# The last tile of a weight pair as two halves by seven products, in three feed-forward blocks of an eight-core decoder trunk

## The chip, the cores and the metric

One Trainium2 chip, one program on all 8 cores, one sequence of 2048 tokens and 16 single-token samples on each core (2064 columns). The metric is the device time in microseconds of the slowest core. TensorE is called PE below, VectorE DVE, ScalarE ACT, GpSimd POOL.

## The reference, cut to what matters

Two layers, each a feed-forward block (FFN), a token mixer and another FFN, so four FFNs, each of the form

```python
def swiglu(x, w_gate, w_up, w_down):
    return (jax.nn.silu(x @ w_gate) * (x @ w_up)) @ w_down
# per layer: x = x + 0.5 * swiglu(rms_norm(x, g1), ...); x = x + mixer(rms_norm(x, g)); x = x + 0.5 * swiglu(rms_norm(x, g2), ...)
```

with D_MODEL = 1024, D_FF = 2816, so gate and up are 1024 x 2816 and down is 2816 x 1024.

## The kernel before, in words

The activations lie transposed: 8 chunks of 128 channels by 2064 columns, in 5 tiles, four of 412 columns and the last (tile 4) of 416. In the code the four FFNs are f = 0 to 3, so FFNs 2 to 4 are f = 1 to 3. The 22 blocks of 128 hidden channels, j, are worked off in groups of 6, 8 and 8; after each group its part of the down projection is added onto x. Weights of gate and up come in units of two blocks (j even and j + 1), 1024 x 256.

There are two ways to compute gate and up for a weight unit. The plain way (`products`) takes one j and one tile: 8 matmuls for gate, 8 for up, each 128 x 128 weights by 412 or 416 columns; then ACT writes silu of the gate (`gate`, L1378) and DVE multiplies by the up (L1525). The other way (`seven_products`) takes a 2 x 2 block product, two blocks j by two column tiles, with 7 block products in place of 8 (Strassen in Winograd's form). A pair of tiles p is (0, 1) or (2, 3), and `HALVES` is tile 4 cut into two halves of 208 columns. One such step is 14 products of 4 matmuls, 56 in all, in this order (g is gate, u is up): g1 g2 u1 u2 g6 g5 u6 g7 u5 u7 g4 g3 u4 u3. ACT copies partial results out of PSUM (L1389, 6 per step) and makes 4 silus (L1403); DVE adds 6 times in PSUM (L1600) and multiplies 4 times (L1610).

The seven products need sums of four weight quarters, made by POOL (`weight_sums`, L1854 to L1858, four instructions for a unit, 4 places of which one comes free when the unit's last product is done), and sums of the columns of x, made by DVE once for each FFN and pair (`x_sums`, L1548, four instructions: number 3, 1, 2, 4). They are put aside in a list and taken out one at a time at `spare`: behind the first multiply, behind the second, behind the third and behind the fourth of a step of a full pair, with the one behind the first and the third left out in a step of `HALVES`. Product 6 needs column sum 2, product 5 sum 1, product 7 sum 3, product 4 sum 4; sum 1 is written over x's own columns, so it waits for the last plain product that reads them.

Every engine follows one order written out by the program (`Order.whole`), each in its own queue. ACT's order in a step is: copy of g1, copy of u1, silu of the quarter (0, 0), which waits for DVE's sum of g, copy of g6, copy of u6, copy of g7 and so on. PE's g7 waits for the copy of g6.

In FFNs 2 to 4 the first unit (j = 0) is plain for all tiles. For the second unit (j = 2) the order is: pair 0 by seven products; tile 4 plain, for j = 2 and for j = 3; pair 1 by seven products. The column sums of tile 4 are put aside behind the plain tile and are taken out in pair 1's step. The third unit (j = 4, the last of the group) is pair 0, halves, pair 1. Where neither case holds, a unit is pair 0, pair 1, halves. `release` marks the step in which POOL is told to make the sums of the next units; behind the unit, `pair_done` lets POOL refill its two weight slots by DMA.

Of the kernel before, what the change touches and what calls it, by code (L numbers as in the profile page):

```python
# [26 lines left out]
NT = len(TILES)  # L27
# [62 lines left out]
HALVES = NPAIR  # L90
# [52 lines left out]
class Waits:  # L143
# [5 lines left out]
    def new(self, *marks):  # L149
        out = []  # L150
        for mark in marks:
            if mark is None:
                continue
            sig, value, place = mark
            if self.covered.get(sig.by, 0) < place:
                self.covered[sig.by] = place
                out.append((sig.handle, value))
        return out
# [7 lines left out]
def weight_units():  # L166
    def ffn(f):
        for j0, n in FFN_GROUPS:
            for j in range(j0, j0 + n, 2):
                yield f, "gate", j  # L170
                yield f, "up", j
            for mp in range(4):
                yield f, "down", j0, mp

    yield from ffn(0)
    for cp in range(4):
        yield "pw1", "a", cp
        yield "pw1", "g", cp
    for mp in range(4):
        yield "pw2", mp  # L180
    yield from ffn(1)
    yield from ffn(2)
    for cp in range(4):
        for kind in "chb":
            yield "bin", kind, cp
    for mp in range(4):
        yield "bout", mp
    yield from ffn(3)
# [5 lines left out]
class Order:  # L194
# [156 lines left out]
        return j < (6 if f == 0 else 2)  # L351

    def plain_last_tile(self, f, j):
        return j < (6 if f == 0 else 4)

    def last_read(self, unit):
        f, kind, j = unit[:3]
# [108 lines left out]
    def ffn(self, f, hold=3):  # L466
        rate = 4 if f == 1 else 2
        self.start_sums(f)
        for gi, (j0, n) in enumerate(FFN_GROUPS):
            last = gi == len(FFN_GROUPS) - 1  # L470
            if f == 0 and gi == 0:
                yield from self.first_group()
            for j in range(j0, j0 + n, 2):
                if f == 0 and gi == 0:
                    continue
                if j == 0:
                    yield from self.next_sums()
                    yield from self.next_sums()
                    for it, (jj, ti) in enumerate(FIRST_ORDER):
                        item = yield from self.products(f, jj, ti)  # L480
                        yield from self.gate(item)
                        yield from self.pump(rate if it < hold else max(rate, 3), hold=it < hold)
                        if it == 3:
                            self.x_sums(f, 0, 0, (3, 1, 2, 4))
                        yield from self.spare(1)
                    yield from self.pair_done(f, j + 1, ("products", f, j + 1, NT - 1))
                    yield from self.next_sums()
                    self.x_sums(f, 0, 1, (3, 1, 2, 4))
                    continue
                turn = not last and j + 2 == j0 + n  # L490
                yield from self.seven_products(f, j, 0)
                if turn:
                    self.h_sums(f, gi, 0)
                elif j > 2:
                    yield from self.seven_products(f, j, 1)
                if j == 2:
                    for jj in range(2):
                        item = yield from self.products(f, j + jj, NT - 1)
                        yield from self.gate(item)
                        yield from self.spare(2)  # L500
                    self.x_sums(f, 0, HALVES, (3, 1, 2, 4))
                else:
                    yield from self.seven_products(f, j, HALVES, release=not turn)
                if j == 2 or turn:
                    yield from self.seven_products(f, j, 1, release=not turn)
                yield from self.pair_done(f, j, ("seven", (f, "up", j), self.last_read((f, "up", j)), 3))
                if turn:
                    self.h_sums(f, gi, 1)
            if not last:
                def last_tile(ms, n=1):  # L510
                    for m in ms:
                        yield "down", f, gi, m, NT - 1, self.bank()
                        yield from self.spare(n)

                yield from last_tile(range(4))
                yield from self.spare(8)
                for _ in range(2):
                    yield from self.next_sums(("h", f, gi))
                for mp in range(4):
                    if f == 0 and gi == 0 and mp in (1, 2):  # L520
                        self.x_sums(0, 0, mp - 1, (3, 1))
                    yield from self.seven_downs(f, gi, mp)
                    if mp < 2:
                        yield "refill", (f, "down", j0, mp), ("seven", (f, "down", j0, mp), 1, 4)
                    if mp < 3:
                        yield from self.next_sums()
                self.x_sums(f, gi + 1, 0, (2, 4))
                yield from last_tile(range(4, 6))
                yield "refill", (f, "down", j0, 2), ("down", f, gi, 5, NT - 1)
                yield from last_tile(range(6, 8))  # L530
                yield "refill", (f, "down", j0, 3), ("down", f, gi, 7, NT - 1)
                self.x_sums(f, gi + 1, 1, (2, 4))
                yield from self.next_sums(("x", f, gi + 1))
                if f == 0 and gi == 0:
                    self.x_sums(0, 0, HALVES, (3, 1, 2, 4))
            else:
                if f == 0:
                    yield ("taps_load",)
                yield from self.tiled_final_stage("down", FFN_FIRST_UPDATE[f] + gi, (f, gi))
                for mp in range(4):  # L540
                    yield "refill", (f, "down", j0, mp), ("down", f, gi, KC - 1, NT - 1)
# [186 lines left out]
def emit(nc, signals):  # L728
# [762 lines left out]
    def vector(e):  # L1491
# [6 lines left out]
        for what, *a in Order().whole():  # L1498
# [22 lines left out]
            elif what == "gate":  # L1521
                f, j, ti, bg, bu, s = a
                t0, w = TILES[ti]
                jj = j - max(j0 for j0, _ in FFN_GROUPS if j0 <= j)
                e.tensor_tensor(out=HB[:, jj, t0:t0 + w], in0=ST[:, s, 0:w], in1=psum[:, bu, 0:w], op=ALU.mult)._wait_ge(  # L1525
                    *must(silued.at(f, j, ti))).then_inc(*gated.up(f, j, ti))
            elif what == "x_sum":
                f, gi, p, i = a
# [5 lines left out]
                    for x in new(states_out.at("nbs")):  # L1534
                        e.wait_ge(*x)
                if i == 1:
                    last_plain = (f, 5 if f == 0 else 3, NT - 1) if p == HALVES else (f, 5 if f == 0 else 1, 2 * p + 1)
                    for x in new(produced.at(*last_plain), x_summed.at(f, 0, p, 3)):
                        e.wait_ge(*x)
                if gi > 0:  # L1540
# [8 lines left out]
            elif what == "h_sum":  # L1549
                f, gi, p, i = a  # L1550
# [19 lines left out]
            elif what == "down_add":  # L1570
                unit, gi, mp, p, (ba, bb, bc), part = a
                f = unit[0]
# [29 lines left out]
            elif what in ("quarter", "quarter_gate"):  # L1602
                m, n, bg, bu, s, f, j, p = a
                ti = 2 * p + n
                w = pair_width(p)
                jj = j + m - max(j0 for j0, _ in FFN_GROUPS if j0 <= j)
# [5 lines left out]
            elif what == "down":  # L1612
                f, gi, m, ti, b = a
# [331 lines left out]
    with nc.Block() as block:  # L1945
        block.tensor(tensor)
        block.scalar(scalar)
        block.vector(vector)
        block.gpsimd(gpsimd)
        block.sync(sync)  # L1950
# [100 lines left out]
```

## Time and profile before

| | |
|---|---|
| median of the 3 runs shown | 2554.0 us (2258.16, 2554.0, 2564.58) |
| the profiled execution, its own time | 2201.98 us |
| its span, slowest core (core 2) | 2200.4 us |
| spans of all 8 cores | 2198.6 to 2200.4 us |
| PE busy | 2165.8 us, 98% of the span |
| DVE, POOL, ACT busy | 66%, 43%, 41% |

The profiled execution ran at a granted TensorE clock of 0.996 to 0.999 of full speed on every core. Busy time of an engine is no cost by itself; what counts is the time at which PE stands or does more than it must.

### The profile page before, as it was taken

What the parts mean: (1) busy time and instruction counts of PE and PEld (TensorE: products, weight loads), DVE (VectorE), ACT (ScalarE), POOL (GpSimd) and SP (SyncE); (2) the same over time, 40 slices, a digit from 0 to 9 for tenths busy, and PEclk for the clock granted to TensorE, in tenths of its full rate; (3) what the DMA queues carried; (4) which work ended last, traced back from release to release, by engine and by line L of the source; (5) the groups of instructions that cost most, each with busy time, mean ns of one, the idle gap of its engine ahead of it and who ended that gap; (6) DMA issues with size and microseconds to landing.
All of it is one profiled execution on the core that took longest, in us unless ns stands there. A gap on an engine that the chain in (4) does not pass through costs nothing.

```text
span 2200.4 us, 36902 instructions; the slowest of 8 cores (2198.6 to 2200.4 us)
## 1 busy us (share of the span) xinstructions
PE 2165.8 (98%) x14194; PEld 1272.6 (58%) x14194; DVE 1452.3 (66%) x2615; ACT 892.5 (41%) x1836; POOL 938.3 (43%) x884
## 2 busy tenths in 40 slices
PE   7999999999999999999999999999999999999998
PEld 3556656555545556656555565565555555565664
DVE  3486765664588786766577757666655768667656
ACT  4414325442477425325444252354322343351544
POOL 2355343430477545244363544326100564535525
PEclk9999999999999999999999999999999999999999
DMA  9243324347500433333333334331433243333234
GB/s 213 32 58 39 46 32 49 48 67 170 98 2 12 57 47 41 50 39 39 39 39 40 47 39 58 39 39 20 61 39 32 30 53 48 45 39 44 34 39 154
DMA packets 189279, 116.65 MB, mean 53 GB/s; under 512 B 12336, under 2 KB 186576, under 8 KB 189104
## 3 DMA queue, kind: packets, MB, share of 16 engines
q0 software_dynamic: 170048, 90.66, 32.1%
q1 hardware_dynamic: 18512, 22.78, 3.5%
q8 instruction: 112, 1.84, 0.4%
q10 hardware_dynamic: 544, 0.85, 0.1%
q14 instruction: 63, 0.52, 0.1%
HBM read 183.29 MB, written 14.88 MB: 90 GB/s over the span
## 4 chain that ended last, share of the span: by engine, by line
PE 93%; DVE 3%; issue 1%; ACT 1%; DMA 1%; POOL 0%; DVEq 0%; POOLq 0%
PE ps L1065 90%; PE ps L1221 2%; DMA arena<-xT 1%; DVE ps L1600 1%; DVE arena L1518 1%; DVE arena L1583 1%; DVE arena L1569 0%; PE ps L1240 0%; DVE arena L1610 0%; DVE arena L1548 0%; ACT arena L1389 0%; POOL arena L1812 0%; ACT arena L1403 0%; POOL arena L1868 0%; DVE arena L1513 0%
## 5 line engine op out<-in xcount | busy, mean ns | idle before, releaser
L1065 PE MATMUL ps<-arena 128*128 128x412 bf16 (+2 forms) x12855 | 2081.9, 325 | 10.3 <-ACT arena L1389 3.2
L1065 PEld LDWEIGHTS ps<-arena 128*128 128x128 bf16 x12855 | 1230.9, 97 | 861.3 <-DVE arena L1518 7.1
L1600 DVE TENSOR_TENSOR ps<-arena,ps 128x412 f32<-128x412 f32 (+1 forms) x666 | 345.1, 523 | 293.1 <-ACT arena L1389 230.1
L1389 ACT ACTIVATE arena<-ps 128x412 f32<-128x412 f32 (+1 forms) x666 | 305.2, 459 | 399.8 <-PE ps L1065 399.3
L1812 POOL TENSOR_TENSOR arena<-arena 128x412 f32<-128x412 f32 (+3 forms) x222 | 236.3, 1064 | 167.2 <-ACT arena L1324 153.2
L1854 POOL TENSOR_TENSOR arena<-arena 128x512 bf16<-128x512 bf16 (+1 forms) x108 | 121.3, 1123 | 362.4 <-PE ps L1065 234.7
L1403 ACT ACTIVATE arena<-ps 128x412 f32<-128x412 f32 (+1 forms) x444 | 191.5, 460 | 154.9 <-DVE ps L1600 154.4
L1610 DVE TENSOR_TENSOR arena<-arena,ps 128x412 bf16<-128x412 f32 (+1 forms) x444 | 228.6, 515 | 36.5 <-DVE ps L1600 1.9
L1583 DVE SCALAR_TENSOR_TENSOR arena<-ps,arena 128x412 f32<-128x412 f32 x384 | 212.9, 586 | 48.3 <-PE ps L1065 28.8
L1518 DVE SCALAR_TENSOR_TENSOR arena<-arena,ps 128x412 bf16<-128x412 f32 (+2 forms) x270 | 164.6, 638 | 72.4 <-ACT ps L1353 72.3
L1324 ACT ACTIVATE arena<-arena 128x412 f32<-128x412 f32 (+1 forms) x254 | 135.8, 545 | 176.7 <-DVE arena L1624 116.1
L1624 DVE SCALAR_TENSOR_TENSOR arena<-ps,arena 128x412 f32<-128x412 f32 (+1 forms) x223 | 130.0, 586 | 59.9 <-PE ps L1065 59.6
L1776 POOL DMA_DIRECT2D arena<-ffn_w_gate x43 | 38.9, 905 | 280.1 <-PE ps L1065 278.1
L1858 POOL TENSOR_TENSOR arena<-arena 128x512 bf16<-128x512 bf16 (+1 forms) x108 | 127.0, 1176 | 8.5
L1856 POOL TENSOR_TENSOR arena<-arena 128x512 bf16<-128x512 bf16 (+1 forms) x108 | 126.0, 1167 | 0.0
L1394 ACT ACTIVATE ps<-ps 128x412 f32<-128x412 f32 x64 | 31.9, 498 | 224.6 <-PE ps L1065 224.2
L1855 POOL TENSOR_TENSOR arena<-arena 128x512 bf16<-128x512 bf16 (+1 forms) x108 | 122.6, 1135 | 0.0
L1548 DVE TENSOR_TENSOR arena<-arena 128x1648 bf16<-128x1648 bf16 (+1 forms) x76 | 86.7, 1141 | 0.0
L1776 POOL DMA_DIRECT2D arena<-ffn_w_down x48 | 42.2, 882 | 94.9 <-PE ps L1065 94.9
L1525 DVE TENSOR_TENSOR arena<-arena,ps 128x412 bf16<-128x412 f32 (+1 forms) x66 | 38.0, 581 | 64.2 <-ACT arena L1378 64.0
L1378 ACT ACTIVATE arena<-ps 128x412 f32<-128x412 f32 (+1 forms) x66 | 33.7, 513 | 97.0 <-PE ps L1065 94.6
L1221 PE MATMUL ps<-arena 128*32 128x512 bf16 x1088 | 65.5, 380 | 1.8 <-issue 1.8
(95 smaller groups left out, 773.6 us busy)
## 6 DMA issues: line engine op xcount, KB each, us to landing
arena<-ffn_w_gate POOLq DMA_DIRECT2D x43, 512.0 KB, 7.8
arena<-ffn_w_up POOLq DMA_DIRECT2D x43, 512.0 KB, 9.4
arena<-ffn_w_down POOLq DMA_DIRECT2D x32, 512.0 KB, 8.9
yT<-arena SPq DMA_DIRECT2D x16, 412.0 KB, 3.4
arena<-ffn_w_down POOLq DMA_DIRECT2D x16, 384.0 KB, 7.3
arena<-a_w_pw POOLq DMA_DIRECT2D x12, 512.0 KB, 13.3
arena<-b_w_in POOLq DMA_DIRECT2D x12, 512.0 KB, 8.7
vb<-arena SPq DMA_DIRECT2D x8, 512.0 KB, 6.0
```

Source lines behind the costliest of these rows:

```text
L1065: mm = e.matmul(psum[:, b, 0:w], lhs, rhs, start=(k == 0 and not onto), stop=(k == len(terms) - 1), skip_group_check=onto)
L1324: e.activation(out=ring[:, 1 + i % nr, 0:w], in_=X[:, m, t0:t0 + w], func=AF.Square)._wait_ge(*must(x_of_norm(n, ti, m))).then_inc(*square ...
L1389: e.activation(out=SQF[:, row, 0:w], in_=psum[:, ba, 0:w], func=AF.Copy)._wait_ge(*must(sevened.at((f, kind, j), p, i))).then_inc(*copied. ...
L1403: e.activation(out=ST[:, s, 0:w], in_=psum[:, bg, 0:w], func=AF.Silu)._wait_ge(*must(ready)).then_inc(*silued.up(f, j + m, ti))
L1518: e.scalar_tensor_tensor(out=dst[:, c, t0:t0 + w], in0=X[:, c, t0:t0 + w], scalar=ccol(NORM_GAIN[n] + c), in1=root_of(n, ti, bank), op0=AL ...
L1583: e.scalar_tensor_tensor(out=X[:, m, t0:t0 + TW], in0=psum[:, b, 0:TW], scalar=0.5, in1=X[:, m, t0:t0 + TW], op0=ALU.mult, op1=ALU.add)._w ...
L1600: e.tensor_tensor(out=psum[:, out, 0:w], in0=SQF[:, row, 0:w], in1=psum[:, other, 0:w], op=ALU.add)._wait_ge(*must(ready)).then_inc(*quart ...
L1610: e.tensor_tensor(out=HB[:, jj, pair_of_tiles(p)[n]], in0=ST[:, s, 0:w], in1=psum[:, bu, 0:w], op=ALU.mult)._wait_ge(*must(silued.at(f, j ...
L1624: e.scalar_tensor_tensor(out=X[:, m, t0:t0 + w], in0=psum[:, b, 0:w], scalar=0.5, in1=X[:, m, t0:t0 + w], op0=ALU.mult, op1=ALU.add)._wait_ge(
L1812: e.tensor_tensor(out=out[:, 0:w], in0=other[:, 0:w], in1=mine[:, 0:w], op=ALU.add).then_inc(*added.up(n, ti, m))
L1856: e.tensor_tensor(out=s1, in0=s0, in1=a11, op=ALU.subtract)._wait_ge(*must(weight_summed.at(unit, 0))).then_inc(*weight_summed.up(unit, 1))
L1858: e.tensor_tensor(out=s3, in0=a12, in1=s1, op=ALU.subtract)._wait_ge(*must(weight_summed.at(unit, 1))).then_inc(*weight_summed.up(unit, 3))
```

## The change: tile 4 of the second unit by seven products

In FFNs 2 to 4 the second unit (j = 2) now runs pair 0, pair 1, halves, as the units further on do. The column sums of tile 4 are put aside ahead of pair 1's step and are again taken out in it. Their sum 1 now waits for tile 4 of j = 1 in place of j = 3. The last step that reads the unit's weights and weight sums, and the step in which the next sums are asked of POOL, is now that of the halves.

```diff
     def plain_last_tile(self, f, j):
-        return j < (6 if f == 0 else 4)
+        return self.plain_pair(f, j)
...
                 yield from self.seven_products(f, j, 0)
                 if turn:
                     self.h_sums(f, gi, 0)
-                elif j > 2:
+                else:
+                    if j == 2:
+                        self.x_sums(f, 0, HALVES, (3, 1, 2, 4))
                     yield from self.seven_products(f, j, 1)
-                if j == 2:
-                    for jj in range(2):
-                        item = yield from self.products(f, j + jj, NT - 1)
-                        yield from self.gate(item)
-                        yield from self.spare(2)
-                    self.x_sums(f, 0, HALVES, (3, 1, 2, 4))
-                else:
-                    yield from self.seven_products(f, j, HALVES, release=not turn)
-                if j == 2 or turn:
-                    yield from self.seven_products(f, j, 1, release=not turn)
+                yield from self.seven_products(f, j, HALVES, release=not turn)
+                if turn:
+                    yield from self.seven_products(f, j, 1)
...
-                    last_plain = (f, 5 if f == 0 else 3, NT - 1) if p == HALVES else (f, 5 if f == 0 else 1, 2 * p + 1)
+                    last_plain = (f, 5 if f == 0 else 1, NT - 1) if p == HALVES else (f, 5 if f == 0 else 1, 2 * p + 1)
```

## Rows read from the trace of the kernel before

**Rows 1.** Spans and clock by core (two of eight) and by die.
```profile
core 2: 2200.4 us, clock 0.999
core 3: 2199.3 us, clock 0.996
...
die 0 (median of its cores): 2199.0 us, clock 0.998
die 1 (median of its cores): 2199.4 us, clock 0.998
```

**Rows 2.** The page, chain that ended last: shares by engine.
```profile
PE 93%; DVE 3%; issue 1%; ACT 1%; DMA 1%; POOL 0%; DVEq 0%; POOLq 0%
```

**Rows 3.** Busy time by stretch, FFN 2, second unit and the two steps behind it.
```profile
core 2: us, PE busy (x) PEld busy (x) DVE busy (x) ACT busy (x) POOL busy (x), PEclk, DMA share, GB/s
731.67:741.44 9.77, 9.77 (x57) 5.44 (x56) 7.23 (x9) 4.82 (x10) 8.96 (x8) 1.00 0.64 82
741.44:747.07 5.63, 5.63 (x33) 3.12 (x32) 5.47 (x8) 1.03 (x2) 3.89 (x3) 1.00 0.00 0
747.07:756.85 9.78, 9.78 (x58) 5.45 (x57) 5.39 (x9) 4.81 (x10) 1.03 (x2) 1.00 0.01 2
756.85:767.37 10.52, 9.94 (x57) 5.37 (x56) 8.12 (x15) 4.83 (x11) 4.75 (x5) 1.00 0.57 73
767.37:772.36 4.99, 4.99 (x57) 4.93 (x56) 3.48 (x10) 3.05 (x10) 0.00 (x0) 1.00 0.05 8
```

**Rows 4.** Chain of work in time: where PE starts again in FFNs 2, 3, 4.
```profile
762.47 17.05 PE ps L1065 x124
...
1182.59 17.06 PE ps L1065 x124
...
1827.18 17.05 PE ps L1065 x124
```

**Rows 5.** DVE's timeline in FFN 2, pair 1's step and the next.
```profile
751.26 0.58 DVE L1548 TENSOR_TENSOR arena<-arena 128x832 bf16<-128x832 bf16 x1
...
756.00 1.18 DVE L1548 TENSOR_TENSOR arena<-arena 128x832 bf16<-128x832 bf16 x1
...
760.88 1.08 DVE L1600 TENSOR_TENSOR ps<-arena,ps 128x412 f32<-128x412 f32 x2
```

**Rows 6.** POOL's timeline in FFN 2 (weight sums, then the refill).
```profile
734.09 1.18 POOL L1854 TENSOR_TENSOR arena<-arena 128x512 bf16<-128x512 bf16 x1
...
743.57 1.83 POOL L1858 TENSOR_TENSOR arena<-arena 128x512 bf16<-128x512 bf16 x1
755.82 0.91 POOL L1854 TENSOR_TENSOR arena<-arena 128x384 bf16<-128x384 bf16 x1 [10.42 <-PE ps L1065]
...
759.99 1.69 POOL L1776 DMA_DIRECT2D arena<-ffn_w_down  x2
```

**Rows 7.** The chain of work in time, FFN 2, ahead of PE's start.
```profile
760.96 0.51 DVE ps L1600
761.48 0.02 issue
761.50 0.51 ACT arena L1403
762.01 0.41 ACT arena L1389
```

**Rows 8.** DVE's timeline in FFN 2 from pair 0's step on.
```profile
735.85 2.52 DVE L1548 TENSOR_TENSOR arena<-arena 128x1648 bf16<-128x1648 bf16 x1
...
740.60 1.89 DVE L1548 TENSOR_TENSOR arena<-arena 128x1648 bf16<-128x1648 bf16 x1
...
743.39 1.00 DVE L1548 TENSOR_TENSOR arena<-arena 128x1648 bf16<-128x1648 bf16 x1
...
745.50 1.01 DVE L1548 TENSOR_TENSOR arena<-arena 128x1648 bf16<-128x1648 bf16 x1
746.43 0.58 DVE L1525 TENSOR_TENSOR arena<-arena,ps 128x416 bf16<-128x416 f32 x1
```

**Rows 9.** PE's timeline in FFN 1, the same two steps.
```profile
168.47 7.57 PE L1065 MATMUL ps<-arena 128*128 128x412 bf16 x56 [1.00 <-ACT arena L1389]
176.47 3.72 PE L1065 MATMUL ps<-arena 128*128 128x208 bf16 x34 [0.43 <-ACT arena L1389]
```

**Rows 10.** DVE's timeline in FFN 1, end of pair 1's step.
```profile
172.53 0.81 DVE L1548 TENSOR_TENSOR arena<-arena 128x832 bf16<-128x832 bf16 x1
173.26 0.58 DVE L1600 TENSOR_TENSOR ps<-arena,ps 128x412 f32<-128x412 f32 x1
173.75 0.57 DVE L1610 TENSOR_TENSOR arena<-arena,ps 128x412 bf16<-128x412 f32 x1
174.25 0.58 DVE L1600 TENSOR_TENSOR ps<-arena,ps 128x412 f32<-128x412 f32 x1
174.93 0.58 DVE L1610 TENSOR_TENSOR arena<-arena,ps 128x412 bf16<-128x412 f32 x1
175.43 0.65 DVE L1600 TENSOR_TENSOR ps<-arena,ps 128x208 f32<-128x208 f32 x2
```

**Rows 11.** Busy time by stretch, FFN 1, unit j = 6: pair 1, then halves.
```profile
162.43:173.38 10.95, 9.95 (x58) 5.36 (x57) 9.44 (x16) 4.59 (x10) 9.94 (x8) 1.00 0.01 1
173.38:178.98 5.60, 5.17 (x58) 4.83 (x56) 4.10 (x11) 3.06 (x10) 0.34 (x1) 1.00 0.00 0
```

**Rows 12.** Busy time by stretch, FFN 2, unit j = 6: both pairs, then halves.
```profile
820.43:839.99 19.56, 19.56 (x114) 10.90 (x113) 12.66 (x22) 9.34 (x20) 9.88 (x9) 1.00 0.46 54
839.99:844.98 4.99, 4.99 (x57) 4.94 (x56) 3.48 (x10) 3.05 (x10) 0.34 (x1) 1.00 0.01 3
```

**Rows 13.** The page, costliest groups: all weight loads of the plain and seven-product matmuls.
```profile
L1065 PEld LDWEIGHTS ps<-arena 128*128 128x128 bf16 x12855 | 1230.9, 97 | 861.3 <-DVE arena L1518 7.1
```

## The prediction

> **What bounds the kernel now.** I read the cores first: all within 2 us of each other at a clock of 0.996 and above [rows 1], so core 2 stands for all and the clock is no term of the sum. Then the chain of work that ended last: PE holds 93% of it [rows 2]. What the change is worth is therefore what it does to the time in which PE multiplies and to the moments in which PE stands. So the next view is that of busy time by stretch, with the stretches cut where the shape of the matmuls changes [rows 3]. In FFN 2 the second unit is pair 0 (9.77 us), tile 4 plain (5.63), pair 1 (9.78); behind it stands the next unit's pair 0 with 10.52 us where 9.78 would do, so 0.74 us in which PE waits, and then that unit's halves by seven products in 4.99 us. PE starts again at 762.47, and the same break, followed by the same 124 matmuls and 17.05 us, stands in FFNs 3 and 4 [rows 4]: one pattern, three times.
>
> Why PE stood there is to be read in DVE's queue. DVE's sum of the products g1 and g2, due at some 758.4, began at 760.88, as DVE had column sums of tile 4 in its queue: 0.58 us when alone, 1.18 when POOL made weight sums beside it [rows 5, 6]. ACT works in order, so its silu of quarter (0, 0) (761.50) and the copy of g6 behind it (762.01) came late, and product g7 needs that copy [rows 7]. The rule to carry on with: in a step of full pairs g7 begins 28 matmuls of 0.1746 us (9.78 / 56), 4.89 us, after the step's begin; if DVE's first sum ends later than 1.01 us ahead of that (761.46 to 762.47: the end of this sum, then g7) [rows 4, 5], PE waits for the rest.
>
> **The change part by part, for one FFN.**
>
> Removed: 32 matmuls of 416 columns, 5.63 us of PE [rows 3], with two silus and two multiplies. Added: 56 matmuls of 208 columns, which the next unit's step shows at 4.99 us, 0.089 us each, with the weight loads 4.93 us busy behind them [rows 3]. PE: -0.64 us. The Trainium skill ("TensorE: Matmul & The Clock Gate", LDWEIGHTS) has a rule that speaks against this: a weight load takes the number of its columns over 1.2 GHz, 107 ns for 128. By it 56 loads would be an estimated 5.97 us, and this part would cost 0.34 us and not give 0.64. The trace disagrees: the step of 56 takes 4.99 us, and that is what I take.
>
> Moved, first place: pair 1's step now follows pair 0's directly. The plain tile 4 between them was 5.63 us in which PE asked DVE for two multiplies only, and DVE worked off its arrears there: it was busy 5.47 of it [rows 3]. The arrears come from pair 1's four column sums, 1.0 us alone and 2.52 and 1.89 us beside POOL's weight sums of 734.09 to 745.4 [rows 6, 8]. The Trainium skill ("SBUF — State Buffer", SBUF: two separate sides) says that a DVE instruction with two SBUF inputs and a GpSimd one that reads SBUF exclude each other; by it, too, only sums made while POOL works are stretched, and the rows agree (2.52 against 1.01 us). POOL's and DVE's queues up to here are the same after the change, so DVE comes to the next step's first sum at 746.43, where L1525 stood, and ends it at 747.01. g7 can begin 1.01 later, 748.02. The step begins at 741.44, so g7 would be due at 746.33: **PE waits 1.69 us**. Column sum 2, needed for g6, ends at 744.39 against 744.23; that wait is inside the other.
>
> Second place: the halves' step behind pair 1. With g7 at 748.02, pair 1's step ends at 752.91. Where DVE then stands I read from FFN 1, whose unit j = 6 is this very sequence: there g7 began at 168.47 and the next column sum at 172.53, 4.06 later [rows 9, 10]. So here sum 1 begins at 752.08, and behind it follow, back to back at 0.50 us, an addition, a multiply, column sum 2, an addition, then 0.69 to a multiply that waits for ACT, column sum 4, and the halves' first addition at 752.08 + 0.50 x 4 + 0.50 + 0.69 + 0.50 = 755.77, taking 0.37. (FFN 1 has the same row of instructions without sums 2 and 4 [rows 10].) POOL is idle then: its next weight sums, at 755.82 before, wait for the unit's last reader [rows 6], now the halves' g3. In FFN 1 the halves' g7 began 0.67 after the end of that addition (175.80 to 176.47) [rows 9, 10], so here at 756.81; due it would be at 752.91 + 28 x 0.089 = 755.41. **PE waits 1.40 us**.
>
> Gone: the 0.74 us in the next unit's step. The halves' step leaves DVE 10 short instructions, 3.48 us of 4.99 [rows 3], and no column sums of x; it is up to date within 1.5 us of the step's end, and has 3.8.
>
> At no cost: POOL's sums for the first down unit start some 3 us later (behind the halves' g3, near 759) and the refill of two down units near 763 in place of 759.99 [rows 6]; both are for the down products, which begin with units already there, 20 us on. That cover gone, PE would wait for the 3 us. Sum 1's other wait is for a product that lies further back. ACT has 10 copies and silus more and 2 less, at 3.05 us of 4.99 [rows 3].
>
> Sum for one FFN: -0.64 - 0.74 + 1.69 + 1.40 = +1.71 us, three times +5.1 us. The profiled execution would go from 2201.98 to 2207.1. Against the median of the runs shown, 2554.0, that is 2559.
>
> Bounds of the two waits, which the trace of before shows only in FFN 1: there they are 1.17 and 0.60 us (10.95 - 9.78 and 5.60 - 4.99) [rows 11], with shorter arrears. From below 0.8 (all column sums at 1.0 us) and 0.6: net 0.0, three times 0. From above 1.69 and, with halves' sums 1 and 2 at 1.18 [rows 5], 1.40 + 1.20: net +2.9, three times +8.7, and g6 waiting for sum 2 is inside it. I take the middle values, since the rows beside them are of these very instructions.
>
> **The rivals.**
>
> *The waits don't come.* If ACT's and DVE's arrears don't reach PE, because the order of PE's products hides more than I count, only the gains are left: -0.64 and -0.74, three times -4.1 us: 2197.9 for the profiled execution, 2550 by the median. For it: in later units pair 0, pair 1 and halves run without any wait [rows 12]. Against: those have no column sums of x, and the one that has them does wait [rows 11].
>
> *Slower, by column sums beside POOL.* If POOL's weight sums fall into pair 1's step again, two of tile 4's sums take 1.18 in place of 0.58, the wait in the halves' step grows to 2.6 us, and it is +8.7 us: 2210.7, or 2563. It decides as soon as POOL works between 752 and 755; against it stands POOL's wait for the halves' g3.
>
> *The saving of the products isn't there.* The weight loads, 97 ns each [rows 13] beside matmuls of 89, could set the pace (56 x 0.097 = 5.4 us), so that 0.2 us are saved in place of 0.64: +6.5 us in all, 2208.5 or 2560. Against it: 4.99 us in the same kernel [rows 3].
>
> **How the numbers follow.** Forecast, two new waits, +2 to +8 us: 0.66. No waits, -4: 0.13. POOL beside the sums, +9: 0.12. Loads set the pace: 0.04. Something not seen: 0.05. By the change alone the likeliest range is -4 to +10 us, so 2550 to 2564 against 2559. A measurement of this kernel can tell about 2% from no change, that is 44 us of 2202, or 15 us in each FFN, more than the whole tile-4 step; none of the cases reaches it. Within 2%: 0.97, faster 0.01, slower 0.02. The recorded time is another matter: the same kernel stood at 2202 in its profiled execution and at 2258 to 2565 in the three runs, depending on the state the chip was in. A range for it must go from 2202 - 4 = 2198 to 2565 + 10 = 2575, though the change accounts for 14 us of it.
>
> **What would show it.** Right: in FFNs 2 to 4 the 416-column matmuls of j = 2 and 3 are gone (32 in each, 96 in all) and 168 of 208 columns more; in the step behind pair 0 the 56 matmuls take 11.4 to 11.5 us with PE released by ACT's L1389 at its 29th; the halves behind them take 6.4 us; the next unit's pair 0 takes 9.78; POOL's weight sums of 384 columns begin behind the halves. Wrong, if pair 1's step takes under 10.5 us or the halves under 5.5; if L1548's 832-column instructions there last 1.18; or if a wait appears in the down products, which would be the later refill.

## The result, and the profile after

The changed kernel takes 2208.63 us in the median of 18 runs, the kernel before 2204.35 in the median of 18. Eight of the 18 runs of the kernel before (the three shown ahead of the prediction among them) and two of the changed one took 2258 to 2641 us, those two with a granted clock down to 0.82 on one die, so ratios and medians from here on are those of the other runs: 2208.4 against 2203.4 us, a ratio of 1.0023 with a 95% interval of 1.0014 to 1.0032. So the change costs 5.0 us, and a measurement of this kernel can tell that from nothing.

The profiled execution took 2208.13 us, its span is 2206.5 us, 6.1 more than before. First the busy time by stretch, FFN 2, cut where the shape of the matmuls changes, as in [rows 3]: tile 4 of the first unit, then pair 0, pair 1 and the halves of the second unit, then pair 0 and the halves of the third.

```profile
727.58:733.21 5.63, 5.63 (x34) 3.13 (x33) 4.21 (x6) 1.03 (x2) 0.92 (x1) 1.00 0.01 3
733.21:742.99 9.78, 9.78 (x58) 5.45 (x57) 7.25 (x9) 4.81 (x10) 8.97 (x8) 1.00 0.62 80
742.99:754.47 11.48, 10.17 (x58) 5.21 (x57) 9.58 (x16) 4.49 (x10) 3.89 (x3) 1.00 0.00 0
754.47:760.85 6.38, 5.17 (x58) 4.90 (x57) 4.88 (x13) 3.07 (x10) 0.35 (x1) 1.00 0.01 3
760.85:770.62 9.77, 9.77 (x58) 5.45 (x57) 5.53 (x12) 4.87 (x11) 4.85 (x6) 1.00 0.59 73
770.62:775.62 5.00, 5.00 (x58) 4.94 (x57) 3.50 (x10) 3.05 (x10) 0.00 (x0) 1.00 0.12 18
```

To be seen: pair 1's step is 11.48 us where 9.78 would do, the halves 6.38 where 4.99 would do, and the 10.52 of [rows 3] is now 9.77. From the begin of pair 0 to the end of the third unit's pair 0 it is 37.41 us; before, it was 35.70 (767.37 - 731.67). That is 1.71 us, and FFNs 3 and 4 repeat it (11.48 and 6.38 us in each). The same view of FFN 4, pair 1 and halves:

```profile
1810.88:1822.36 11.48, 10.18 (x57) 5.21 (x56) 9.58 (x16) 4.49 (x10) 3.90 (x3) 1.00 0.01 2
1822.36:1828.74 6.38, 5.17 (x57) 4.89 (x56) 4.88 (x13) 3.06 (x10) 0.34 (x1) 1.00 0.01 1
```

Three times 1.71 is 5.1 us. The rest of the span's 6.1 does not come from the change: already in FFN 1, where both kernels do the same, this execution is 2.65 us later than the one before (g7 of pair 1's step at 171.12 against 168.47 [rows 9]), a lateness that it has from its first 87 us; 1.1 of it are made up before FFN 2 begins, and some 0.6 behind it.

The work of PE by shape shows that the change did what it says: 96 matmuls of 416 columns fewer, 168 of 208 more. First two groups of before, then the same of after:

```profile
L1065 PE MATMUL ps<-arena 128*128 128x416 bf16 x1446 | 265.5, 339 | 1.7 <-DVE arena L1525 1.3 <-DVE arena L1518 0.4
L1065 PE MATMUL ps<-arena 128*128 128x208 bf16 x1960 | 181.0, 253 | 0.6 <-ACT arena L1389 0.4
...
L1060 PE MATMUL ps<-arena 128*128 128x416 bf16 x1350 | 248.1, 339 | 1.7 <-DVE arena L1520 1.3 <-DVE arena L1513 0.4
L1060 PE MATMUL ps<-arena 128*128 128x208 bf16 x2128 | 196.8, 253 | 4.2 <-ACT arena L1384 4.1
```

Nearly all of the 4.1 us that the last group waited for ACT's copy are the waits in the halves of FFNs 2 to 4 (1.21 each) and the old one in FFN 1 (0.43). L1384 is L1389 of before, as all lines behind the edit are five lower: DVE's column sums are L1543, its sums in PSUM L1595, its multiplies L1605, POOL's weight sums L1849 to L1853. In the rows of some experiments the same lines are one to four higher again.

DVE's timeline in FFN 2 gives the cause of both waits. It answers to [rows 5, 8]:

```profile
742.13 1.90 DVE L1543 TENSOR_TENSOR arena<-arena 128x1648 bf16<-128x1648 bf16 x1
...
747.05 1.01 DVE L1543 TENSOR_TENSOR arena<-arena 128x1648 bf16<-128x1648 bf16 x1
747.97 1.08 DVE L1595 TENSOR_TENSOR ps<-arena,ps 128x412 f32<-128x412 f32 x2
...
755.10 0.59 DVE L1543 TENSOR_TENSOR arena<-arena 128x832 bf16<-128x832 bf16 x1
755.61 0.58 DVE L1595 TENSOR_TENSOR ps<-arena,ps 128x412 f32<-128x412 f32 x1
756.29 0.58 DVE L1605 TENSOR_TENSOR arena<-arena,ps 128x412 bf16<-128x412 f32 x1
756.79 0.58 DVE L1543 TENSOR_TENSOR arena<-arena 128x832 bf16<-128x832 bf16 x1
757.30 0.65 DVE L1595 TENSOR_TENSOR ps<-arena,ps 128x208 f32<-128x208 f32 x2
```

The step of pair 1 began at 742.99 and the first addition of its own came at 747.97, behind the last column sum. The halves began at 754.47 and their first addition came at 757.30, behind tile 4's last column sum. The chain of waits joins that to PE, in pair 1's step and in the halves: addition, ACT's silu, ACT's copy, product g7.

```profile
748.06 0.51 DVE ps L1595
...
748.59 0.51 ACT arena L1398
749.10 0.41 ACT arena L1384
...
749.56 2.28 PE ps L1060 x12
...
757.38 0.30 DVE ps L1595
...
757.70 0.34 ACT arena L1398
758.05 0.24 ACT arena L1384
...
758.34 0.71 PE ps L1060 x6
```

POOL's timeline shows the later sums and refill, which answer to [rows 6]; behind the refill no down product waits longer than before.

```profile
760.50 0.91 POOL L1849 TENSOR_TENSOR arena<-arena 128x384 bf16<-128x384 bf16 x1 [13.55 <-PE ps L1060]
...
764.09 1.69 POOL L1771 DMA_DIRECT2D arena<-ffn_w_down  x2
```

### The profile page after: what moved, and what is told of

It reads as the page before. It is cut to its first block, busy times and chain, and to the rows that moved or that the text cites. A ratio compares the mean times of both kernels' runs of the same rounds, so it can differ in the third digit from the quotient of the medians.

```text
span 2206.5 us, 37130 instructions; the slowest of 8 cores (2204.7 to 2206.5 us)
## 1 busy us (share of the span) xinstructions
PE 2168.2 (98%) x14266; PEld 1278.6 (58%) x14266; DVE 1456.2 (66%) x2639; ACT 897.9 (41%) x1860; POOL 938.5 (43%) x884
## 3 DMA queue, kind: packets, MB, share of 16 engines
q8 instruction: 113, 1.85, 0.4%
## 4 chain that ended last, share of the span: by engine, by line
PE 91%; DVE 4%; issue 2%; DMA 1%; ACT 1%; POOL 1%; DVEq 0%; POOLq 0%; ACTq 0%
PE ps L1060 88%; PE ps L1216 2%; DMA arena<-xT 1%; DVE ps L1595 1%; DVE arena L1605 1%; DVE arena L1513 1%; DVE arena L1543 1%; DVE arena L1578 1%; PE ps L1235 0%; DVE arena L1564 0%; ACT arena L1384 0%; ACT L1344 0%; ACT arena L1398 0%; POOL arena L1780 0%; POOL arena L1807 0%
## 5 line engine op out<-in xcount | busy, mean ns | idle before, releaser
L1595 DVE TENSOR_TENSOR ps<-arena,ps 128x412 f32<-128x412 f32 (+1 forms) x684 | 351.4, 518 | 297.7 <-ACT arena L1384 234.1
L1384 ACT ACTIVATE arena<-ps 128x412 f32<-128x412 f32 (+1 forms) x684 | 310.7, 456 | 401.8 <-PE ps L1060 401.3
L1849 POOL TENSOR_TENSOR arena<-arena 128x512 bf16<-128x512 bf16 (+1 forms) x108 | 122.4, 1134 | 369.9 <-PE ps L1060 243.8
L1398 ACT ACTIVATE arena<-ps 128x412 f32<-128x412 f32 (+1 forms) x456 | 195.3, 457 | 162.2 <-DVE ps L1595 161.7
L1605 DVE TENSOR_TENSOR arena<-arena,ps 128x412 bf16<-128x412 f32 (+1 forms) x456 | 233.0, 511 | 36.4 <-DVE ps L1595 0.9
L1853 POOL TENSOR_TENSOR arena<-arena 128x512 bf16<-128x512 bf16 (+1 forms) x108 | 126.3, 1170 | 8.5
L1389 ACT ACTIVATE ps<-ps 128x412 f32<-128x412 f32 x64 | 31.9, 498 | 224.6 <-PE ps L1060 224.2
L1543 DVE TENSOR_TENSOR arena<-arena 128x1648 bf16<-128x1648 bf16 (+1 forms) x76 | 83.2, 1094 | 0.0
L1373 ACT ACTIVATE arena<-ps 128x412 f32<-128x412 f32 (+1 forms) x60 | 30.6, 513 | 87.2 <-PE ps L1060 84.8
```

Of the source, the lines that this page charges most:

```text
L1384: e.activation(out=SQF[:, row, 0:w], in_=psum[:, ba, 0:w], func=AF.Copy)._wait_ge(*must(sevened.at((f, kind, j), p, i))).then_inc(*copied. ...
L1398: e.activation(out=ST[:, s, 0:w], in_=psum[:, bg, 0:w], func=AF.Silu)._wait_ge(*must(ready)).then_inc(*silued.up(f, j + m, ti))
L1595: e.tensor_tensor(out=psum[:, out, 0:w], in0=SQF[:, row, 0:w], in1=psum[:, other, 0:w], op=ALU.add)._wait_ge(*must(ready)).then_inc(*quart ...
L1605: e.tensor_tensor(out=HB[:, jj, pair_of_tiles(p)[n]], in0=ST[:, s, 0:w], in1=psum[:, bu, 0:w], op=ALU.mult)._wait_ge(*must(silued.at(f, j ...
L1853: e.tensor_tensor(out=s3, in0=a12, in1=s1, op=ALU.subtract)._wait_ge(*must(weight_summed.at(unit, 1))).then_inc(*weight_summed.up(unit, 3))
```

## The experiments

Theory A is that of the prediction: DVE's arrears from column sums reach PE over ACT's queue. Theory B: two steps of full pairs in a row wait by themselves, whatever column sums there are. Theory C: the loss lies in the narrow matmuls or in POOL's later sums and refill. Ratios are to the kernel before, measured again beside each group of runs (2202.3 us for the first four, 2202.6 for the last four). The changed kernel was not measured again beside them; its ratio is 1.0023, and a difference to it, being one of two ratios, is good to some 3 us. For small differences the stretches of the trace are therefore the better evidence.

### Pair 1's column sums early

```diff
                         if it == 3:
                             self.x_sums(f, 0, 0, (3, 1, 2, 4))
-                        yield from self.spare(1)
+                        if it == 7:
+                            self.x_sums(f, 0, 1, (3, 1, 2, 4))
+                        yield from self.spare(2 if it == 9 else 1)
...
                     yield from self.next_sums()
-                    self.x_sums(f, 0, 1, (3, 1, 2, 4))
```

> The changed kernel with one thing moved: pair 1's four column sums are made in the plain first unit of FFNs 2 to 4 (behind its last three products) and no longer in pair 0's step. Theory A (DVE's arrears from these sums reach PE over ACT's queue): pair 0 and pair 1 of the second unit take 19.55 us together in place of 21.26, the halves behind them keep their 6.38, so 5.1 us less than the changed kernel, about the time of the kernel before (2204.3). Theory B (the wait comes from the order of the steps itself: PSUM banks, ACT's and DVE's ordinary work of two pairs in a row): 21.26 stays. Theory C (the loss is in the narrow matmuls or in POOL's later sums and refill): no step gets shorter.

Measured: 2218.3 us, ratio 1.0071 (1.0055 to 1.0088), so some 10 us slower than the changed kernel, which no theory expected. The stretches of FFN 2 on the slowest core: pair 0, of it the part behind the wait, pair 1, the halves. The last row is pair 0 on core 0 of the same execution.

```profile
729.49:745.47 15.98, 12.83 (x57) 6.31 (x56) 10.19 (x11) 5.33 (x11) 11.37 (x10) 0.79 0.38 50
737.69:743.50 5.81, 5.81 (x18) 2.55 (x19) 1.59 (x4) 1.88 (x5) 3.98 (x4) 0.50 0.00 0
745.47:755.25 9.78, 9.78 (x57) 5.45 (x56) 6.14 (x12) 4.30 (x9) 0.00 (x0) 1.00 0.00 0
755.25:761.63 6.38, 5.17 (x57) 4.89 (x56) 4.88 (x13) 3.06 (x10) 0.34 (x1) 1.00 0.01 3
...
728.72:741.79 13.07, 9.92 (x58) 5.37 (x56) 10.09 (x12) 4.90 (x11) 11.38 (x10) 1.00 0.49 61
```

Pair 1's wait is gone, and the halves keep their 6.38, as theory A said. But pair 0's step now has a wait of 3.3 us. On core 7 the granted clock is at 0.50 (1.2 GHz) for the 18 matmuls behind it, some 3 us more (18 of 0.342 in place of 0.175 us). Core 0 had the same wait and kept its clock, and its step takes 13.07 in place of 15.98. Over all 8 cores and three FFNs this wait stands 23 times, and the clock fell behind 17 of them. DVE and POOL show where the wait is from:

```profile
730.75 5.43 DVE L1544 TENSOR_TENSOR arena<-arena 128x1648 bf16<-128x1648 bf16 x2
```

```profile
731.91 1.18 POOL L1850 TENSOR_TENSOR arena<-arena 128x512 bf16<-128x512 bf16 x1
733.02 1.17 POOL L1851 TENSOR_TENSOR arena<-arena 128x512 bf16<-128x512 bf16 x1
734.13 1.16 POOL L1852 TENSOR_TENSOR arena<-arena 128x512 bf16<-128x512 bf16 x1
735.37 1.81 POOL L1854 TENSOR_TENSOR arena<-arena 128x512 bf16<-128x512 bf16 x1
```

Of the two column sums the second ran from 731.86 to 736.18, 4.32 us for an instruction of 1.0, and ended only behind POOL's third. The same sum took 4.28 to 4.33 us in 23 of the 24 places; in the other (core 1, FFN 2) it took 1.78 and PE waited 1.85 there. The mechanism of theory A is the same, an instruction of DVE that comes late; what made it late is POOL, far beyond what the prediction had weighed.

### Tile 4's column sums in the first gap of pair 1's step

```diff
-                    yield from self.seven_products(f, j, 1)
+                    yield from self.seven_products(f, j, 1, first=4 if j == 2 else None)
...
         yield ("quarter", 0, 0, gb, ub, 0) + key
-        yield from self.spare(hooks)
+        yield from self.spare(hooks if first is None else first)
```

> The changed kernel with one thing moved: in pair 1's step of the second unit all four column sums of tile 4 are taken out behind the first multiply, where DVE stands idle, and none in the second half of the step. Theory A: the halves' step falls from 6.38 to 5.0 us, pair 1's step keeps its wait of 1.7 us; 4.2 us less than the changed kernel in all. Theory B or C: the halves keep 6.38, as the same instructions are issued in the same steps.

Measured: 2205.07 us, ratio 1.0011 (0.9999 to 1.0022). Pair 1's step, then the halves:

```profile
739.90:751.89 11.99, 10.33 (x58) 5.12 (x57) 11.35 (x18) 4.52 (x11) 5.26 (x4) 1.00 0.06 7
751.89:756.88 4.99, 4.99 (x50) 4.36 (x49) 3.83 (x9) 2.65 (x8) 0.00 (x0) 1.00 0.02 3
```

The wait in the halves is gone with the same instructions in the same steps; only their places changed, which rules theories B and C out for it. Pair 1's step has 0.5 us more, as four sums, begun late, no longer fit the gap. That leaves 0.9 us less for each FFN in place of the 1.4 expected, 2.6 in all, which the two ratios agree with and could not show alone.

### POOL's weight sums ahead of the refill

```diff
+                    yield from self.next_sums()
                     yield from self.pair_done(f, j + 1, ("products", f, j + 1, NT - 1))
-                    yield from self.next_sums()
```

> The changed kernel with POOL's sums for gate of the third unit put ahead of the refill that waits for the first unit's last product, so that POOL is done with its sums 5 us earlier and stands beside fewer of pair 1's column sums. Theory A with the stretch of the sums as its source: the sum that took 1.89 takes 1.0, pair 1's wait falls from 1.7 to 0.8 us, the halves' wait stays at 1.39; 2.7 us less than the changed kernel. If the stretch is no part of it: no change.

Measured: 2204.54 us, ratio 1.001 (1.000 to 1.002), 2.9 us below the changed kernel by the ratios, at the edge of what they can tell. Pair 1's step and the halves:

```profile
741.58:752.17 10.59, 10.00 (x58) 5.37 (x56) 8.69 (x16) 4.59 (x10) 0.00 (x0) 1.00 0.00 0
752.17:758.55 6.38, 5.17 (x57) 4.89 (x56) 4.88 (x13) 3.06 (x10) 0.34 (x1) 1.00 0.01 3
```

Pair 1's wait fell from 1.70 to 0.81 and the halves' stayed, as written down. Half of the first wait is the stretch of column sums beside POOL; that the other half is the sums themselves is shown by the run that takes them away, further on. POOL's later sums and its refill kept their place (758.21, 6.04 us behind the begin of the halves, as in the changed kernel), so this part does not come from them.

### Two of tile 4's sums made twice

```diff
+                if f > 0 and p == HALVES and i in (2, 4):
+                    e.tensor_tensor(out=x_sum(p, i), in0=one, in1=two, op=ALU.subtract).then_inc(*x_summed.up(f, gi, p, i, "once"))
+                    for x in new(x_summed.at(f, gi, p, i, "once")):
+                        e.wait_ge(*x)
                 e.tensor_tensor(out=x_sum(p, i), in0=one, in1=two, op=ALU.subtract).then_inc(*x_summed.up(f, gi, p, i))
```

> The changed kernel with tile 4's column sums 2 and 4 each made twice in FFNs 2 to 4 (the second with the same result, behind the first), so the suspected cost is doubled at its place. Theory A: each copy holds DVE some 0.7 us longer, the halves' step grows from 6.38 to 7.6 to 7.8 us, three times, so 4 us more in all; pair 1's step stays. Theory C (PE or POOL set the halves' step): 6.38 stays.

Measured: 2214.01 us, ratio 1.0053 (1.0036 to 1.0070), 6.6 us above the changed kernel by the ratios, in place of 4. Pair 1's step, the halves and their last part on the slowest core (7); the last row is the halves on core 6:

```profile
740.91:752.38 11.47, 10.16 (x57) 5.21 (x56) 9.57 (x16) 4.49 (x10) 3.89 (x3) 1.00 0.01 1
752.38:761.23 8.85, 6.41 (x58) 5.60 (x57) 6.74 (x16) 3.41 (x11) 0.98 (x2) 0.87 0.01 2
757.65:761.23 3.58, 3.58 (x29) 3.23 (x30) 1.91 (x6) 1.68 (x6) 0.98 (x2) 0.69 0.00 0
...
752.52:760.28 7.76, 5.32 (x57) 4.83 (x56) 6.05 (x15) 3.07 (x10) 0.34 (x1) 1.00 0.01 2
```

Pair 1's step didn't move and the halves' did, as theory A has it; theory C is out. The waits grew by 1.4 us (0.64 at product g6, which now waits for sum 2, and 2.13 at g7, against 1.38), and where the clock held, as on core 6, the halves take 7.76 us, inside the expected 7.6 to 7.8. What was not expected is the clock: on core 7 it fell behind these waits, to 0.69 in the mean of the last 29 matmuls, which is 1.1 us more in the halves, and more in the step behind. That happened at 9 of the 24 places. Core 6, where it never did, has a span 4.0 us longer than in the changed kernel (2209.4 against 2205.4), core 7 one 5.9 longer.

### Pair sums early, and POOL waits for them

The first experiment's edit, and:

```diff
-                    yield from self.next_sums()
+                    yield from self.next_sums(("x", f, 0))
```

> As the run with pair 1's column sums early, and POOL's weight sums for the third unit now wait for the last of these column sums. That run lost 3.3 us in pair 0's step, where one column sum took 4.32 us beside three POOL instructions. If it was shut out by them (Theory A), no column sum takes over 1.1 us here, pair 0 and pair 1 take 19.55 us together, the halves keep 6.38: 5.1 us less than the changed kernel, level with the kernel before (2202.5). If the early place itself was at fault (arrears of the plain unit), some 3 us of waiting in pair 0's step stay and it is 9 to 10 us slower than before.

Measured: 2202.96 us, ratio 0.9999 (0.9988 to 1.0009). Both pairs together, then the halves; under it DVE's and POOL's timelines at the first experiment's place:

```profile
730.93:750.50 19.57, 19.57 (x113) 10.82 (x112) 13.30 (x23) 9.62 (x20) 10.71 (x10) 1.00 0.38 41
750.50:756.88 6.38, 5.17 (x58) 4.90 (x57) 4.88 (x13) 3.06 (x10) 0.34 (x1) 1.00 0.01 3
```

```profile
732.19 2.13 DVE L1544 TENSOR_TENSOR arena<-arena 128x1648 bf16<-128x1648 bf16 x2
```

```profile
734.53 1.15 POOL L1850 TENSOR_TENSOR arena<-arena 128x512 bf16<-128x512 bf16 x1 [1.17 <-DVE arena L1544]
```

The two column sums that took 5.43 take 2.13, and POOL, which now waits for them, hinders nothing. Theory B falls: two full pairs in a row take 19.57 us. And it settles the first experiment: the place was right, POOL's beginning there was not.

### The kernel before, tile 4's sums in the gap

```diff
-                    yield from self.seven_products(f, j, 1, release=not turn)
+                    yield from self.seven_products(f, j, 1, release=not turn, first=None if turn else 4)
```

> The kernel before, tile 4 plain in its old place, with only the four column sums of tile 4 moved behind the first multiply of pair 1's step. Theory A: the wait of 0.74 us in the step behind goes, 10.52 becomes 9.78, three times: 2.2 us less than before, ratio 0.999. Theory C: 10.52 stays.

Measured: 2200.29 us, ratio 0.9991 (0.9980 to 1.0002). Pair 1 and the next pair 0 together:

```profile
746.45:766.00 19.55, 19.55 (x114) 10.90 (x112) 12.76 (x23) 9.86 (x21) 5.18 (x6) 1.00 0.25 29
```

Before, they took 20.30 [rows 3]. The 0.74 us are gone from the trace in all three FFNs; the time's interval reaches to 1.0002, so the 2 us are shown by the stretch and only made likely by the time. So half and more of the 4.1 us that the change could give was to be had without it.

### Both moves together, and the same in FFN 1

The edits of the pair sums early with POOL behind them and of tile 4's sums in the gap, on the changed kernel:

> The changed kernel with both: pair 1's column sums early with POOL behind them, and tile 4's sums in the first gap of pair 1's step. Theory A: no wait left in the second unit, 9.78 + 9.78 + 4.99 + 9.78, so the change keeps its whole gain of 0.64 + 0.74 us, three times: 4.1 us less than before, ratio 0.998, 9.2 us less than the changed kernel. Theory B: a wait of over 1 us stays in pair 1's step, as two full pairs follow each other.

Measured: 2198.32 us, ratio 0.9974 (0.9954 to 0.9994); 0.998 was expected, and the medians give 0.9981. Both pairs, halves, next pair 0, next halves:

```profile
730.41:750.01 19.60, 19.60 (x113) 10.83 (x112) 15.29 (x26) 9.86 (x21) 10.71 (x10) 1.00 0.39 41
750.01:755.00 4.99, 4.99 (x57) 4.93 (x56) 3.49 (x10) 3.05 (x10) 0.34 (x1) 1.00 0.01 3
755.00:764.78 9.78, 9.78 (x58) 5.46 (x57) 5.54 (x13) 4.88 (x11) 4.86 (x6) 1.00 0.42 36
```

No wait is left in these steps but 0.04 us. This version beats both kernels. Tile 4 by seven products is worth its 0.64 us an FFN once the column sums are out of the way: against the run before this one, which has the plain tile and no wait either, it is 2.0 us faster (2198.32 and 2200.29), where three times 0.64 is 1.9.

In FFN 1, with three of the column sums taken out in pair 0's first gap on top:

```diff
-                yield from self.seven_products(f, j, 0)
+                yield from self.seven_products(f, j, 0, first=3 if (f, j) == (0, 6) else None)
```

> The one before, and in FFN 1 the column sums of unit j = 6 all made in pair 0's step, three of them in its first gap. There stand waits of 1.17 and 0.59 us by the same mechanism. Theory A: the 0.59 of the halves goes and the 1.17 falls to under 0.7, so 1.0 to 1.8 us less than the kernel without it, ratio to before 0.997 to 0.998. If these waits come from elsewhere: the same as without it.

Measured: 2197.98 us, ratio 0.9979 (0.9968 to 0.9990): no difference to the version without it (2198.32) that can be told. The halves there fell from 5.60 to 5.00 us, but pair 1 rose from 10.95 to 11.19, as two column sums of tile 4 still ran beside POOL, which had begun at 160.39, and took 1.58 and 1.47 us in place of 0.58. The expected fall of the 1.17 us didn't come, and by the stretches the gain is 0.36 us in place of 1.0 to 1.8.

```profile
163.64:174.83 11.19, 9.94 (x57) 5.37 (x56) 8.79 (x15) 4.83 (x11) 6.87 (x6) 1.00 0.00 1
174.83:179.83 5.00, 5.00 (x58) 4.95 (x57) 3.49 (x10) 3.05 (x10) 0.34 (x1) 1.00 0.00 0
```

## Why the prediction was right in its mechanism and wrong in its level

**The level was wrong.** The step "Against the median of the runs shown, 2554.0, that is 2559" put the sum of +5.1 us on a base of 2554, which is 351 us above where the kernel before lies (2203.4). This is the step that failed. Measured were 2208.63, far outside the 2550 to 2564 that the prediction called likeliest by the change alone; the same sum on the profiled execution's own time, 2201.98, gave 2207.1. The profiled execution was the sound base. The recorded range of 2198 to 2575 does hold the measured time, but only by being 377 us wide: its high end came from the same step and said nothing of the change.

**What can be told was wrong.** "About 2% from no change" was too coarse: over 16 runs of one and 10 of the other the interval is 0.09% to either side, and +0.23% lies clear of it. The change made the kernel slower, and the text filed that under no change, as by its own bound of 2% it had to; the sum of +5.1 us named the sign.

**The matmuls**: -0.64 us, held; in the version without waits the halves take 4.99. The 5.97 us that the prediction gave as the other estimate for 56 weight loads did not come here either.

**The wait in pair 1's step**: predicted 1.69, measured 1.70 (11.48 - 9.78). In parts it is 0.06 at u2, 0.25 at g6, which waits for column sum 2, and 1.38 at g7. The prediction had seen the second (0.16) and not the first, and had rightly put it inside the whole, since what g7 waits for is set by DVE and not by where PE stands. That it comes from pair 1's column sums is shown by the run that made them early with POOL behind; that half of it (0.89) is the stretch beside POOL, by the run with POOL's sums first.

**The wait in the halves**: predicted 1.40, measured 1.39. FFN 1's row of instructions was a good measure of where DVE would stand: the first addition was due 2.86 us behind the step's begin (755.77 - 752.91) and came 2.83 behind it (757.30 - 754.47). Shown by the sums in the gap, which took it away, and by the sums made twice, which let it grow.

**The 0.74 us gone, the refill hidden**: both held. POOL's sums began at 760.50 and the refill at 764.09, each at the place in the sequence that was worked out, and no down product waited for them.

**The rivals**: the waits came, tile 4's sums ran without POOL beside them (0.58 to 0.59 us each), and the loads didn't set the pace.

What the prediction had not seen is how far POOL can hold a column sum. The worst row it had was one of 2.52 us; the first experiment made one of 4.32. It also took the clock as no term of the sum, which held for waits of 1.4 us and did not for the longer ones of two experiments.

## What to carry to other kernels

Before a step with slack is replaced by a tighter one, ask which engine used its slack to catch up: a plain tile that PE finds slow was here DVE's time for arrears, and taking it away cost more (3.1 us) than the faster products and the old wait gave (1.4 us). The remedy was not to go back to the old order, which had a wait of the same kind, but a place for the small sums where their engine is idle, and a wait on the other engine where the two hinder each other. Take the base of a forecast from the execution whose clock and spans can be seen, not from the median of a few runs whose spread is sixty times the effect.

## What the runs showed of the hardware

A DVE instruction with both operands in SBUF (bf16, 128x1648) takes 1.00 us alone and took 1.9, 2.5 and 4.32 us beside POOL instructions on SBUF. The longest is shown as begun at 731.86, 0.05 us ahead of POOL's first; it outlasted three POOL instructions that followed each other without a wait between them, and ended behind the third. The Trainium skill ("SBUF — State Buffer", SBUF: two separate sides) tells of a lock held for a whole instruction; here the trace adds that the waiting engine can lose more than one turn. DVE's sums and multiplies with an operand in PSUM (412 columns) kept their 0.57 to 0.59 us beside POOL throughout the trace of before and of after.

The granted clock after a wait of PE is told by all 8 cores and three FFNs. After a wait of 3.3 us it fell in 17 of 23 places and stayed at 1.00 in 6; after one of 2.13, with one of 0.64 shortly ahead, it fell in 9 of 24; after the 48 waits of 1.4 us in the changed kernel it never fell. So the length of the wait alone does not settle it, and what does stays open. Where it fell at once, it stood at 0.50 for the next 18 matmuls and nearly doubled what the wait cost.
